# Seven block products for eight in the second half of an mLSTM input projection, with weight differences made by GpSimd

## The edit

The second half of mx becomes a pair by seven products (mx1), placed after mx0. Its differences and those of mo are made by GpSimd, each set as soon as the pair that used the same scratch quarters has ended on TensorE (rz1 for mx1, mx0 for mo). VectorE no longer makes the differences of mo; it combines mx1 between the fourth and the fifth block of the convolution, and the zr product moves behind the combination of mx0. ScalarE copies one quarter of mx1 in place of four direct results.

```diff
--- before.py
+++ after.py
@@ -338,7 +338,7 @@
         row_sums_of = [s[:, 0:2048].rearrange("p (i k t) -> p i k t", i=4, k=4) for s in (s2, s7)]
         early = [quarter(s) for s in (s6[:, 0:1024], s6[:, 1024:2048], s7[:, 0:1024])]
         late_in = [quarter(s) for s in (s7[:, 1024:2048], z1[:, 0:1024], z1[:, 1024:2048])]
-        extra_in = {"rz0": early, "rz1": late_in, "mx0": early, "mo": late_in, "mo1": late_in[1:] + [quarter(tmp[:, 1024:2048])],
+        extra_in = {"rz0": early, "rz1": late_in, "mx0": early, "mx1": late_in, "mo": early, "mo1": late_in[1:] + [quarter(tmp[:, 1024:2048])],
                     "mz0": extra_of[0], "mz1": extra_of[1]}
         zth = s5[:, 0:1024].rearrange("p (t c) -> p t c", t=TT)
         parts = [tmp[:, 256 + CW * i:256 + CW * (i + 1)] for i in range(5)]
@@ -399,10 +399,13 @@
         chunk_of = {tag: L0 + i for i, tag in enumerate(tail)}
 
         BY_TOKEN = ("mo", "mo1", "mz0", "mz1")
-        IN_KEYS = ("rz0", "rz1", "mx0", "mo", "mo1", "mz0", "mz1")
+        BY_POOL = ("mx1", "mo")
+        IN_KEYS = ("rz0", "rz1", "mx0", "mx1", "mo", "mo1", "mz0", "mz1")
+        DVE_KEYS = [key for key in IN_KEYS if key not in BY_POOL]
         PAIRS_IN = {"rz0": [("in2", D), ("in2", D + CW)],
                     "rz1": [("in2", D + 2 * CW), ("in2", D + 3 * CW)],
                     "mx0": [("in2", 2 * D), ("in2", 2 * D + CW)],
+                    "mx1": [("in2", 2 * D + 2 * CW), ("in2", 2 * D + 3 * CW)],
                     "mo": [("in2", 3 * D), ("in2", 3 * D + CW)],
                     "mo1": [("in2", 3 * D + 2 * CW), ("in2", 3 * D + 3 * CW)],
                     "mz0": [("in2", 4 * D), ("in2", 4 * D + CW)],
@@ -431,8 +434,8 @@
                 of = zm if key in ("mz0", "mz1") else oth
                 return tuple(of[:, tt, c + j * CW:c + (j + 1) * CW] for tt in (1, 0) for j in range(2))
             m = 4 * int(key[2])
-            if key == "mx0":
-                return tuple(mxv[:, 2 * n:2 * n + 2, PAD + h * P:PAD + (h + 1) * P]
+            if key in ("mx0", "mx1"):
+                return tuple(mxv[:, m + 2 * n:m + 2 * n + 2, PAD + h * P:PAD + (h + 1) * P]
                              for h, n in ((1, 0), (1, 1), (0, 0), (0, 1)))
             return tuple(zr[:, m + 2 * n:m + 2 * n + 2, h * P:(h + 1) * P] for h, n in ((1, 0), (1, 1), (0, 0), (0, 1)))
 
@@ -963,9 +966,10 @@
                             ws = of_weights(full(chunk()), full(chunk()), extra_in[key])
                             zst[key] = ws
                         ws = zst[key]
-                        pair = 10 * l + IN_KEYS.index(key)
-                        if i in (2, 5):
-                            pe.wait_ge(S["sums_ready"], 4 * pair + (3 if i == 2 else 4))
+                        if i in (2, 5) and key in BY_POOL:
+                            pe.wait_ge(S["first_sums"], 12 * l + 4 * BY_POOL.index(key) + (3 if i == 2 else 4))
+                        elif i in (2, 5):
+                            pe.wait_ge(S["sums_ready"], 4 * (9 * l + DVE_KEYS.index(key)) + (3 if i == 2 else 4))
                         if key == "rz0" and i in (2, 3, 6):
                             pe.wait_ge(S["hsums_ready"], 4 * l + (2 if i == 2 else 3 if i == 3 else 4))
                         if i % 2 == 0:
@@ -987,15 +991,9 @@
                             used()
 
                     zst = {}
-                    for pk in IN_KEYS[0:3]:
+                    for pk in IN_KEYS[0:4]:
                         for i in range(7):
                             in_product(pk, i)
-                    for j in range(2, 4):
-                        w = chunk()
-                        for m in range(2):
-                            projT(w, m, hT, A, f"mx{l}{2 * j + m}")
-                        used()
-
                     for i in range(7):
                         in_product("mo", i)
 
@@ -1134,7 +1132,7 @@
                                             mm = tr(b[:, i * T + tt * P:i * T + (tt + 1) * P],
                                                     hh[:, tt, (2 * n + i) * P:(2 * n + i + 1) * P])
                                     mm.then_inc(Y.done, 1)
-                            pair = 10 * l + 6 + 2 * p + kh
+                            pair = 9 * l + 5 + 2 * p + kh
                             ws = of_weights(full(chunk()), full(chunk()), extra_of[kh])
                             ys = of_rows((thr, ymT)[kh], row_sums_of[kh])
                             if (p, kh) == (0, 0):
@@ -1145,7 +1143,7 @@
                                     product(0, 0, 1, *late_product).then_inc(chunk_used, 1)
                                 if i in (2, 5):
                                     if p == kh == 0:
-                                        pe.wait_ge(S["first_sums"], 4 * l + 4)
+                                        pe.wait_ge(S["first_sums"], 12 * l + 12)
                                     else:
                                         pe.wait_ge(S["sums_ready"], 4 * pair + (3 if i == 2 else 4))
                                 if i in (2, 3, 6):
@@ -1576,9 +1574,7 @@
                     m = 4 * int(pk[2])
                     step(f(mth[:, m:m + 4, :], zr[:, m:m + 4, :], ACT.Tanh, scale=0.5), S["rz_tanh"])
                 pair_copy("mx0")
-                act.wait_ge(A.free, A.upto(f"mx0{l}3"))
-                for m in range(4, KB):
-                    out_copy(mxv[:, m, PAD:PAD + T], T)
+                pair_copy("mx1")
 
                 act.wait_ge(S["rg_root_wanted"], l + 1)
                 step(f(tl[:, :, :], tl[:, :, :], ACT.Sqrt), S["rg_root"])
@@ -2089,7 +2085,7 @@
                     v.wait_ge(A.free, n - 1)
                     half = lambda k: pair_half(key, A.bank(n), k)
                     if i == 0:
-                        v.wait_ge(S["pair_copied"], 7 * l + 1 + IN_KEYS.index(key))
+                        v.wait_ge(S["pair_copied"], 8 * l + 1 + IN_KEYS.index(key))
                         ins = tten(c11, half(1), c12, ALU.add)
                     elif i == 1:
                         step(tten(c12, half(0), c12, ALU.add))
@@ -2137,16 +2133,15 @@
                 in_combine("rz1", 2)
                 in_combine("rz1", 3)
                 v.wait_ge(S["rz_tanh"], 2 * l + 2)
-                step(stt(zr[:, :, :], mth[:, :, :], 1.0, zr[:, :, :], ALU.add, ALU.mult))
                 for i in range(4):
                     in_combine("mx0", i)
+                step(stt(zr[:, :, :], mth[:, :, :], 1.0, zr[:, :, :], ALU.add, ALU.mult))
                 for m in range(KB):
-                    if m >= 4:
-                        v.wait_ge(A.free, A.upto(f"mx{l}{m}"))
+                    if m == 4:
+                        for i in range(4):
+                            in_combine("mx1", i)
                     conv(mc, mxv, lambda j, m: colL[:, l, V_MCW + j * KB + m:V_MCW + j * KB + m + 1],
                          lambda m: colM[:, l, m:m + 1], m, S["mconv_ready"])
-                    if m == 3:
-                        in_sums("mo")
                 for m in range(KB):
                     v.wait_ge(S["mtanh_ready"], l * KB + m + 1)
                     step(stt(mc[:, m, :], mth[:, m, :], 1.0, mc[:, m, :], ALU.add, ALU.mult), S["mc_ready"])
@@ -2465,6 +2460,14 @@
             step(g.memset(mxv[:, :, 0:PAD], 0.0))
             step(g.memset(vaug[:, :, :, MLD:VW], 1.0), S["pads_ready"])
             for l in range(LAYERS):
+                for key, freed_by in (("mx1", "rz1"), ("mo", "mx0")):
+                    na, nb = (chunk_of["in2", l, at] for _, at in PAIRS_IN[key])
+                    for n in (na, nb):
+                        g.wait_ge(slot_full[slot[n]], fill_value[n])
+                    g.wait_ge(A.done, A.upto(f"{freed_by}{l}3"))
+                    w = of_weights(full(slots_of[slot[na]]), full(slots_of[slot[nb]]), extra_in[key])
+                    for d, s, e in (("T3", "B22", "B12"), ("T1", "B12", "B11"), ("T2", "B22", "T1"), ("T4", "B21", "T2")):
+                        step(g.tensor_tensor(w[d], w[s], w[e], ALU.subtract), S["first_sums"])
                 na, nb = (chunk_of["out2", l, 0, i] for i in range(2))
                 for n in (na, nb):
                     g.wait_ge(slot_full[slot[n]], fill_value[n])
```

## What the kernel has to compute

```python
for l in range(2):
    h = rms_norm_2(x, norm_g[l]) * (1.0 + scale[:, None, :]) + shift[:, None, :]
    u = h @ w_in[l]
    rg_x, rg_z, ml_x, ml_o, ml_z = jnp.split(u, split_pts, axis=-1)
    y_rg = rglru(causal_depthwise_conv(rg_x, ...), ...) * jax.nn.silu(rg_z)
    # mlstm_branch:
    xc = jax.nn.silu(causal_depthwise_conv(ml_x, conv_w, conv_b))
    q = block_diag(xc, w_q); k = block_diag(xc, w_k); v = block_diag(ml_x, w_v)
    ...
    h = jax.nn.sigmoid(heads(ml_o)) * cell
    ...
    x = x + gate[:, None, :] * (jnp.concatenate([y_rg, y_ml], axis=-1) @ w_out[l])
```

## The kernel as it stood

| | |
|---|---|
| time, median of 3 runs | 919.05 us (918.51 to 919.12) |
| profiled execution | 920.8 us, span 919.1 us |
| granted TensorE clock, mean of the span | 0.981 of full |
| TensorE busy | 866.6 us (94%) |
| VectorE busy | 563.5 us (61%) |
| ScalarE / GpSimd busy | 259.4 us (28%) / 98.9 us (11%) |
| layer 0, convolution over mx, one block of features (1 + 3 operations, 128x256) | 0.41 + 1.52 us |
| layer 0, product of zr with its tanh, one operation, 128x2048 | 2.29 us |
| layer 0, mc product, 8 operations | 3.64 us |
| layer 0, matmuls of mx0 / direct mx / mo / mq and mk begin at | 509.16 / 521.67 / 535.48 / 547.75 us |

### Its profile

One profiled execution on the slowest core, in us unless ns is written; L12 is line 12 of the kernel. 1 busy time (PEld: TensorE's weight loads), 2 busy tenths in 40 slices (PEclk: granted clock), 3 DMA queues, 4 the chain that ended last, 5 costly groups with the idle time before them and its releaser, 6 DMA issues.

```text
span 919.1 us, 13972 instructions
## 1 busy us (share of the span) xinstructions
PE 866.6 (94%) x5402; PEld 697.5 (76%) x5402; DVE 563.5 (61%) x1087; ACT 259.4 (28%) x560; POOL 98.9 (11%) x107
## 2 busy tenths in 40 slices
PE   9999999999999997668899999999999999999996
PEld 8878887888655654233789988787888998887785
DVE  5388857656222222102577798877846779987784
ACT  3356333013211121011336044033021804313311
POOL 5265000021000000000100000070000000006011
PEclk9999999999999999889999999999999999999999
DMA  9959885899899999999553435232454444532321
GB/s 334 413 200 354 360 324 203 322 423 420 363 421 420 421 419 421 421 421 400 164 200 139 183 129 193 92 109 92 183 184 138 150 153 179 184 125 105 114 92 48
DMA packets 35510, 230.14 MB, mean 250 GB/s; under 512 B 6032, under 2 KB 6064, under 8 KB 8816
## 3 DMA queue, kind: packets, MB, share of 16 engines
q1 hardware_dynamic: 31232, 222.05, 62.2%
q0 software_dynamic: 1408, 5.30, 1.6%
q10 hardware_dynamic: 2800, 1.85, 0.6%
HBM read 228.13 MB, written 1.06 MB: 249 GB/s over the span
## 4 chain that ended last, share of the span: by engine, by line
PE 75%; DVE 10%; SPq 7%; DMA 4%; ACT 2%; issue 2%; DVEq 0%; POOL 0%; ACTq 0%; POOLq 0%
PE bank L507 12%; PE bank L1121 10%; PE bank L981 8%; PE bank L977 8%; SPq L1244 6%; PE bank L948 6%; PE bank L820 4%; PE bank L1010 3%; PE bank L719 3%; DMA ring<-in_w_up 3%; PE bank L834 3%; PE bank L790 3%; PE bank L881 2%; PE bank L1025 2%; PE bank L549 2%
## 5 line engine op out<-in xcount | busy, mean ns | idle before, releaser
L507 PE MATMUL bank<-hT,ring 128*128 128x256 f32 x512 | 113.6, 380 | 0.0
L507 PEld LDWEIGHTS bank<-hT,ring 128*128 128x128 f32 x512 | 96.1, 190 | 13.7 <-issue 0.8
L1980 DVE TENSOR_TENSOR x<-bank,x 128x512 f32<-128x512 f32 x32 | 22.1, 691 | 107.5 <-issue 79.1
L1121 PE MATMUL bank<-ring,s 128*128 128x256 f32 x256 | 58.3, 380 | 1.1 <-issue 1.1
L948 PE MATMUL bank<-hT,ring 128*128 128x256 f32 x256 | 55.6, 379 | 0.0
L1121 PEld LDWEIGHTS bank<-ring,s 128*128 128x128 f32 x256 | 48.3, 190 | 8.2 <-issue 1.8
L948 PEld LDWEIGHTS bank<-hT,ring 128*128 128x128 f32 x256 | 48.5, 190 | 6.5
L820 PE MATMUL bank<-s,z 128*32 128x256 f32 (+1 forms) x416 | 39.4, 405 | 11.1 <-DMA s<-in_w_gate 6.4
L2474 POOL TENSOR_TENSOR z<-ring 128x1024 f32<-128x1024 f32 x4 | 9.7, 2437 | 371.0 <-PE bank L977 370.9
L820 PE MATMUL bank<-ring,z 128*32 128x256 f32 (+1 forms) x336 | 38.0, 402 | 7.3 <-DMA ring<-in_w_gate 5.0
L820 PEld LDWEIGHTS bank<-s,z 128*32 128x32 f32 (+1 forms) x416 | 22.1, 121 | 29.6 <-issue 19.7
(11 more groups left out here) (507 smaller groups left out, 1859.7 us busy)
## 6 DMA issues: line engine op xcount, KB each, us to landing
ring<-in_layer_pieces SPq DMA_DIRECT2D x64, 1024.0 KB, 5.4
ring<-in_first_pieces SPq DMA_DIRECT2D x48, 1024.0 KB, 7.3
s<-in_w_up SPq DMA_DIRECT2D x14, 1024.0 KB, 23.5
s<-in_w_down SPq DMA_DIRECT2D x14, 1024.0 KB, 26.0
s<-in_w_gate SPq DMA_DIRECT2D x12, 1024.0 KB, 23.5
ring<-in_w_gate SPq DMA_DIRECT2D x11, 1024.0 KB, 21.3
ring<-in_w_up SPq DMA_DIRECT2D x10, 1024.0 KB, 21.6
ring<-in_w_down SPq DMA_DIRECT2D x8, 1024.0 KB, 25.4
```

Source lines behind the costliest of these rows:

```text
L507: mm = pe.matmul(b[:, 0:T], w[:, (k0 + kb) * CW + m * P:(k0 + kb) * CW + (m + 1) * P], rhs[:, kb, :], start=(kb == 0), stop=(kb == nk - 1))
L1121: mm = pe.matmul(product_at(p, i), ys[r][:, kb, :], ws[w][:, kb, :], start=(kh == 0 and kb == 0), stop=(kh == 1 and kb == 3))
```

## Measured

Slower: a run takes 1.9% more time than it did.

The changed kernel takes 936.38 us (median of 6 runs, 935.73 to 938.42), the kernel before on the same chip 919.09 us (918.35 to 920.02). The ratio is 1.019, 95% interval 1.0177 to 1.0202: 17.3 us slower.

What follows compares the result with a forecast made beforehand. It took VectorE's chain before the head products, held by GpSimd's subtractions, as the bound: about 9 us later per layer, 919 + 18 = 937, taken as 936 us for some overlap; 80% range 927 to 942.

Steps and rivals of the forecast that it cites:

- VectorE had no slack in front of the head products: From mx0's last combine at 522.3 us to mo's first at 547.2, VectorE never rests; TensorE reached the head products at 547.7.
- The order costs 0.5 us per layer: VectorE's chain before the head products: differences of 5.0 us out, zr product 2.3 and mx1 combines 3.2 in; +0.5 per layer.
- Seven products save TensorE 1.26 us per layer: On TensorE, a pair takes 12.56 us against 13.82 for eight direct blocks; 2.5 us saved in all, but not to be had.
- Each subtraction holds VectorE for about 2.36 us: GpSimd's four mo subtractions hold VectorE's all-SBUF convolution operations: 4 x 2.36 = 9.4 us, less 0.7, so 8.7 per layer.
- about 9: Forecast delay of the head products' start: about 9 us later per layer, 18 in both layers.
- They alternate, one of each: During the convolution, GpSimd subtractions and VectorE operations take turns, so four subtractions hold VectorE for about 9.4 us, less 0.7.
- Nothing behind gives the delay back: After the head products nothing recovers the 18 us, as loads and VectorE follow TensorE there.
- The way to not slower, 916.5 us: Subtractions slip between convolution operations without holding VectorE, its order hides 0.5 us, TensorE's saving shows; faster 6%, within 0.2% 5%.

## Afterwards

### Why the prediction was right

**The main cause.** The changed kernel is 17.3 us slower, and the time went where it had been looked for: GpSimd's four weight subtractions for mo run beside VectorE's zr product and convolution over mx, stop it for 7.8 us per layer, and VectorE's chain is what the head products wait for. From the end of mx0 to the head products it took 34.5 us per layer and not 25.9. With these subtractions cut to 4 of 256 columns, all else kept, that stretch fell to 26.7 us and the kernel took 922.08 us and not 936.38. With the differences given back to VectorE, 5 us more work for it per layer, it still took only 930.91 us. The unchanged kernel with nothing but four such subtractions added per layer went from 920.02 to 939.5 us.

**VectorE had no slack in front of the head products.** Right. TensorE showed no idle time before the change, yet the head products began at 547.75 us, right behind the combine that VectorE had begun at 547.17. A full engine can hide a second full one: from 522.3 to 547.2 us VectorE had not rested either.

**The order costs 0.5 us per layer even without GpSimd's interference** (5.0 us of differences out, 2.3 of zr product and 3.2 of combines in). Right in kind, a little small. With the subtractions cut short, 26.7 us passed from the end of mx0 to the head products, against 25.9 before: 0.8 us per layer. The seven combines with the hand-over of four banks took 3.5 us (539.56 to 543.07) and not 3.2.

**Seven products save TensorE 1.26 us per layer, and it cannot be had.** Right. A pair took 12.56 us, the direct blocks 13.82. With VectorE freed of the hold, TensorE still waited 2.1 us per layer in front of the head products, and that kernel was 2.1 us slower than the one before. What the saved 1.26 us bought is a longer wait. With the subtractions at full size it was longer still, and came earlier, as forecast: mo waited 6.75 us per layer for the first bank of mx1.

**Each subtraction holds VectorE for about 2.36 us, 8.7 us per layer.** Mechanism right, size somewhat large: 1.83, 1.92 and twice 2.0 us, together 7.8. The operation of 0.41 us that was held took 2.33. Each hold was 0.3 to 0.5 us short of a whole subtraction of 2.36. The two errors, 0.9 too much here and 0.3 too little in the order, left 8.6 us per layer where "about 9" had been said.

**They alternate, one of each.** Right, and it is what makes the price. GpSimd asked again as soon as it had finished, and got its turn after each single operation of VectorE, however short: four subtractions found four operations to stop. In the timeline of the unchanged kernel with four subtractions added, the same: the held block's four operations took 2.10, 2.52, 2.46 and 2.46 us. It goes the other way too: with the subtractions cut to 4 columns of each block (128x16), one that takes 0.22 us alone took 2.15 us behind the zr product of 2.29. The Trainium skill, page "SBUF — State Buffer", section "SBUF: two separate sides", describes an exclusive lock on the port pair of the two engines, held for the whole instruction, which a VectorE operation needs when it has two SBUF inputs or reads one through both ports. The trace agrees: the products with two SBUF inputs were held (0.5 us to 2.5), and the combines, which have one input in PSUM, stayed at 0.42 us. The one-input TENSOR_SCALAR was held as well (0.41 to 2.33 us); whether it read through both ports, no run here shows.

**Nothing behind gives the delay back.** Right within what single executions show: 8.54 + 8.70 us are lost in front of the head products, 17.2 us, and 17.3 us lie between the medians. The two profiled executions differ by 15.2 us, of which 0.9 were gained before this stretch of layer 0 and about 1 between the two layers.

**What the prediction did not have: the clock.** While TensorE waited 6.75 us for mo's first bank, its granted clock fell to 0.50, 1.2 GHz. mo's products then took 15.38 us in layer 1, in place of 12.09. By the rows this cost at most 0.2 us, and only because VectorE's chain was as long: the combine that frees the bank for the head products ended at 797.57 us, the first head product began at 797.72, and the last product of mo ended at 797.88. When the combines were spread so that the wait fell behind mo, the slow matmuls were head products with nobody else to wait for, and the same slow clock made the kernel 5 us slower (941.57 us; 4.2 us by the ratios to the kernel before).

**The way to not slower, 916.5 us, did not come**: it wanted the subtractions to slip in between the convolution's operations without stopping it, and the order's added time to be hidden. The first failed by 7.8 us per layer. The second failed too: with the subtractions cut short the kernel was still 2.1 us slower than the one before.

### What to carry to other kernels

Work that moves from VectorE to GpSimd is not off VectorE's chain if that chain's operations have all their operands in SBUF: here four float32 subtractions of 128x1024 cost it 7.8 us, more than the 5.0 us it had spent on them itself. Give GpSimd such work beside VectorE operations that read PSUM, or beside a stretch in which VectorE waits: the differences for mx1, made there, held one VectorE operation by 2.0 us and delayed nothing. And before speeding up TensorE, look at when the other engine's last result before the next stage is ready; a TensorE without idle time may have a neighbour with none either.

### What the runs showed of the hardware that had not been expected

Where a wait of TensorE lies decides what it costs. A wait of 8.6 us right in front of the head products brought the granted clock to 0.50 at their start and made them 2.4 to 2.8 us longer. The same slow clock, met inside mo by a wait that lies earlier, was hidden behind VectorE. Taking TensorE's first wait away (6.75 us to 0.7) without shortening VectorE's chain made the kernel 4 to 5 us slower, not faster.
